# The last two experts one after the other instead of as a pair

## The chip, the cores and the metric

One NeuronCore of a Trainium2 chip runs the whole program. The metric is the device time of one execution in microseconds (us), given as a median of runs.

## What is computed

Two transformer blocks in float32 over T = 512 tokens of D = 1024 features. The change is in the last layer, a mixture of 16 experts in which each expert picks its own tokens, and in the norm behind it:

```python
def expert_choice_moe(h, w_router, w_gate, w_up, w_down):
    B, L, D = h.shape
    cap = EC_CAPACITY * L // N_EXPERTS                      # 64
    aff = jax.nn.softmax(h.astype(F32) @ w_router.astype(F32), axis=-1)
    gate, idx = lax.top_k(aff.transpose(0, 2, 1), cap)
    xs = jax.vmap(lambda hb, ib: hb[ib])(h, idx)
    a = jnp.einsum('becd,edf->becf', xs, w_gate)            # w_gate, w_up: (16, 1024, 2048)
    b = jnp.einsum('becd,edf->becf', xs, w_up)
    y = jnp.einsum('becf,efd->becd', jax.nn.silu(a) * b, w_down)
    y = y * gate.astype(y.dtype)[..., None]
    return jax.vmap(lambda yb, ib: jnp.zeros((L, D), yb.dtype).at[ib.reshape(-1)].add(
        yb.reshape(-1, D)))(y, idx)
...
        x = x + expert_choice_moe(rms_norm_2(x, norm2_g[i]), w_router[i], w_gate[i], w_up[i], w_down[i])
    return rms_norm_2(x, final_g)
```

An expert has 64 chosen tokens and 24 MB of weights, so the layer reads 384 MB.

## The kernel before

**Weights.** SyncE loads them in slabs of 2 MB into a ring of 8 places (`wring`), in the order of `EXPERT_SLABS`: 8 slabs of gate and up weights for an expert and 4 of down weights. SyncE waits, slab by slab and in order, until TensorE has read what lay in the place (`slab_free`, semaphore `w_read`). The experts go in pairs q = 0 to 7: up of 2q, up of 2q+1, down of 2q, down of 2q+1. A slab of "up" is one transfer of 256 rows of one matrix (two rows in a row for each partition), in expert 0 and 1 it is two transfers of 1 MB, one of gate and one of up, of every second row. The down weights of expert 15 come in smaller pieces: the columns 0 to 511 in four transfers of 1 MB, then two quarters of 256 columns, the last of which ends with two transfers of 512 KB.

**Products.** "Up" of an expert (line 1808) multiplies its 64 tokens by the gate and the up weights, the two on the left and the right 64 columns of the 128x128 array, side by side, and accumulates in the PSUM banks 0 to 3. In float32 each product is two records of the profile. ScalarE takes Silu (line 2174), VectorE multiplies (3269, `hrow`, semaphore `h_ready2`). When both experts of a pair are through, TensorE turns `hrow` round (line 1831, `hT`), and ScalarE copies that out of PSUM (2183). "Down" (1745) again works on two halves of the array side by side. ScalarE weighs its result by the affinities into `yrow` (2163): expert 2q in the partitions 0 to 63, expert 2q+1 in 64 to 127.

**Scatter.** `where` (1727) and `place` (3239) make the one-hot matrix `ohT` (slots x tokens) of a pair; `scatter` (1704) multiplies it by `yrow`, 8 products of 128x512, and VectorE adds each to `H` (3235). Each pair's scatter comes while a later pair is being worked on; that of pair 6 is in expert 14's "up", behind each two slabs. All small products use the PSUM banks 4 to 7 in turn, in the order of `moe_jobs`, and each waits until the bank's last user is drained.

**The end.** Expert 15's "down" is `last_rows` (1693) in three parts of the 1024 columns: 512, 256 and 256 wide (`LAST_PARTS`). After each part ScalarE weighs it (`last_weights`, 2194, two operations), TensorE scatters it for both experts (`last_scatter`, 1674, four products over all 128 partitions), VectorE adds to `H` (`add_rows`, 3235), and ScalarE squares the rows for the norm (2206). The code on TensorE in this order: part 0, the first half of part 1, scatter 0, the second half of part 1, three quarters of part 2, scatter 1, the last quarter of part 2, scatter 2. VectorE's order: for each of the four token tiles add part 0 and `gained` (3287: times the norm's gain); four adds of part 1; `early_means` (3291); four adds of part 2; `last_means` (3296); then for two tiles at a time a root on GpSimd (1060) with its refinement (3302 to 3305) and `late_rows` (3311), and SyncE stores the tiles.

## Time and profile before

| | |
|---|---|
| median of 3 runs | 1992.79 us (1992.77 to 1993.77) |
| the profiled execution's own time | 1992.86 us |
| its span, first to last instruction | 1991.0 us |
| busy in the span | TensorE 94%, VectorE 40%, ScalarE 19%, GpSimd 16% |
| DMA, 1700 to 1860 us | 428 GB/s |
| last two experts' "up", "down", final scatter and norm | 1864 to 1991 us |

The trace numbers time from the start of the span. The chain of work that ended last runs, from 1850 us on, over the landing of an "up" slab of expert 14 (1893 us) and of expert 15 (1933 us), then over TensorE up to 1978 us, and then over the final operations of VectorE and GpSimd.

### The profile page before, as it was taken

What the parts mean: (1) busy time and instruction counts of PE and PEld (TensorE: products, weight loads), DVE (VectorE), ACT (ScalarE), POOL (GpSimd) and SP (SyncE); (2) the same over time, 40 slices, a digit from 0 to 9 for tenths busy, and PEclk for the clock granted to TensorE, in tenths of its full rate; (3) what the DMA queues carried; (4) which work ended last, traced back from release to release, by engine and by line L of the source; (5) the groups of instructions that cost most, each with busy time, mean ns of one, the idle gap of its engine ahead of it and who ended that gap; (6) DMA issues with size and microseconds to landing.
All of it is one profiled execution on the core that took longest, in us unless ns stands there. A gap on an engine that the chain in (4) does not pass through costs nothing.

```text
span 1991.0 us, 21033 instructions
## 1 busy us (share of the span) xinstructions
PE 1879.3 (94%) x8306; PEld 988.6 (50%) x8306; DVE 791.7 (40%) x1703; ACT 387.9 (19%) x763; POOL 316.0 (16%) x399
## 2 busy tenths in 40 slices
PE   8999999999999999998999999899898999989987
PEld 3688854444656544867655434234342433434334
DVE  2456676652888566568555202011110201111013
ACT  1133341204655111013310101001000100100003
POOL 2433200002788010415200000000000000000000
PEclk9999999999999999999999999999999999999999
DMA  9033331112211431221637999999999999999996
GB/s 283 15 85 85 106 127 42 43 53 94 64 43 54 172 104 53 78 47 60 242 137 304 421 421 428 427 428 427 429 427 428 426 428 428 426 429 428 427 429 270
DMA packets 102016, 488.73 MB, mean 245 GB/s; under 512 B 5919, under 2 KB 53370, under 8 KB 76064
## 3 DMA queue, kind: packets, MB, share of 16 engines
q1 hardware_dynamic: 98448, 478.69, 60.0%
q0 software_dynamic: 3184, 8.58, 1.4%
q8 instruction: 67, 1.10, 0.2%
q14 instruction: 29, 0.24, 0.0%
q10 hardware_dynamic: 288, 0.11, 0.0%
HBM read 485.23 MB, written 2.38 MB: 245 GB/s over the span
## 4 chain that ended last, share of the span: by engine, by line
PE 56%; DMA 19%; DVE 6%; POOL 3%; issue 1%; ACT 1%; SPq 0%; DVEq 0%; POOLq 0%; ACTq 0%
DMA arena<-in_w_up 19%; PE bank L1116 11%; PE bank L1745 10%; PE bank L1808 8%; PE bank L1086 6%; PE bank L1123 3%; PE bank L1646 3%; PE bank L1544 2%; PE bank L1793 1%; PE bank L1776 1%; PE bank L1094 1%; PE bank L1492 1%; POOL arena L950 1%; PE bank L1831 1%; PE bank L1076 1%
## 5 line engine op out<-in xcount | busy, mean ns | idle before, releaser
L1808 PE MATMUL bank<-arena 128*64 128x512 f32 x1792 | 415.1, 620 | 70.3 <-DMA arena<-in_w_up 69.6
L1808 PEld LDWEIGHTS bank<-arena 128*64 128x64 f32 x1792 | 145.9, 142 | 338.7 <-issue 337.5
L1116 PE MATMUL bank<-arena 128*128 128x512 f32 x560 | 243.4, 593 | 0.6 <-ACT arena L1978 0.6
L3235 DVE TENSOR_TENSOR arena<-arena,bank 128x512 f32<-128x512 f32 (+1 forms) x68 | 42.9, 654 | 469.2 <-PE bank L1704 440.8
L1086 PE MATMUL bank<-arena 128*128 128x512 f32 x416 | 182.4, 594 | 0.2 <-DVE arena L2798 0.2
L1116 PEld LDWEIGHTS bank<-arena 128*128 128x128 f32 x560 | 105.3, 190 | 129.6 <-issue 128.1
L1060 POOL TENSOR_TENSOR small<-small 128x2 f32<-128x2 f32 x2 | 1.8, 920 | 928.6 <-DVE small L3296 928.6
L2174 ACT ACTIVATE arena<-bank,small 64x512 f32<-64x512 f32 x64 | 43.5, 682 | 524.1 <-issue 238.2
L1257 PE MATMUL bank<-arena 128*128 128x256 f32 x616 | 134.8, 380 | 0.0
L3269 DVE SCALAR_TENSOR_TENSOR arena<-bank,small,arena 64x512 f32<-64x512 f32 x64 | 47.6, 750 | 218.6 <-ACT arena L2174 215.7
L1257 PEld LDWEIGHTS bank<-arena 128*128 128x128 f32 x616 | 116.5, 190 | 18.0 <-issue 2.5
L1879 ACT ACTIVATE arena<-bank 128x512 f32<-128x512 f32 (+3 forms) x114 | 59.9, 530 | 332.8 <-PE bank L1086 60.4
L1086 PEld LDWEIGHTS bank<-arena 128*128 128x128 f32 x416 | 77.6, 190 | 93.9 <-issue 93.9
L1745 PE MATMUL bank<-arena,tab 128*64 128x512 f32 x480 | 106.0, 594 | 0.0
L1745 PE MATMUL bank<-arena 128*64 128x512 f32 x480 | 105.5, 592 | 0.0
L1123 PE MATMUL bank<-arena 128*128 128x256 f32 x448 | 98.1, 380 | 0.5 <-DVE arena L2272 0.5
L1123 PEld LDWEIGHTS bank<-arena 128*128 128x128 f32 x448 | 84.6, 190 | 13.6 <-DVE arena L2272 1.3
L1094 PE MATMUL bank<-arena 128*128 128x512 f32 x192 | 86.3, 605 | 0.8 <-DVE arena L2276 0.8
L1745 PEld LDWEIGHTS bank<-arena 128*64 128x64 f32 x480 | 34.5, 137 | 68.5 <-issue 68.5
L1745 PEld LDWEIGHTS bank<-arena,tab 128*64 128x64 f32 x480 | 33.8, 137 | 64.9 <-issue 64.0
L1646 PEld LDWEIGHTS bank<-arena 128*128 128x128 f32 x512 | 61.1, 196 | 8.5 <-issue 8.5
L851 POOL TENSOR_TENSOR small<-small 128x1 f32<-128x1 f32 x24 | 13.2, 550 | 327.8 <-DVE small L2242 327.8
(374 smaller groups left out, 2260.6 us busy)
## 6 DMA issues: line engine op xcount, KB each, us to landing
arena<-in_w_down SPq DMA_DIRECT2D x60, 2048.0 KB, 26.1
arena<-in_w_gate SPq DMA_DIRECT2D x56, 2048.0 KB, 26.5
arena<-in_w_up SPq DMA_DIRECT2D x56, 2048.0 KB, 30.0
arena<-in_w_gate SPq DMA_DIRECT2D x16, 1024.0 KB, 7.6
arena<-in_w_up SPq DMA_DIRECT2D x15, 1024.0 KB, 9.0
arena<-in_att_w_in SPq DMA_DIRECT2D x24, 512.0 KB, 7.3
arena<-in_rec_w_in SPq DMA_DIRECT2D x12, 1024.0 KB, 5.3
arena<-in_ple_w_gate SPq DMA_DIRECT2D x4, 2048.0 KB, 12.5
```

Source lines behind the costliest of these rows:

```text
L1086: mm = pe.matmul(bank[:, :], w[:, k, c:c + P], xT[:, k, :], start=(k == 0), stop=(k == KT - 1))
L1094: mm = pe.matmul(bank[:, 0:n], xT[:, k, P * i:P * i + P], w[:, k, c:c + n], start=(k == 0), stop=(k == kt - 1))
L1116: mm = pe.matmul(bank[:, :], x[:, k, :], w[:, k, :], start=(k == 0), stop=(k == 3))
L1123: mm = pe.matmul(strips(bank[:, c:c + 256]), w[:, k, :], x(k), start=(k == 0), stop=(k == 3))
L1257: mm = pe.matmul(bank[:, c:c + 256], w[:, k, :], x[:, k, :], start=(k == 0), stop=(k == 3))
L1646: mm = pe.matmul(bank[:, P * k:P * k + P], rows[:, i, 256 * kq + odd:256 * kq + 256:2], ohp[:, i, :], start=(i == 0), stop=(i == TT - 1))
L1745: mm = pe.matmul(bank[64 * half:64 * half + 64, :], hT[b][:, j, hidden(e)], wd[:, j, 512 * half:512 * half + 512], start=(b == 0 and j == ...
L1808: mm = pe.matmul(banks[f][64 * part:64 * part + 64, :], xe[:, k, CAP * (e % 2):CAP * (e % 2) + CAP], w[:, kk, 512 * f:512 * f + 512], star ...
L1879: act.activation(dst, bank[:, :] if src is None else src(bank), func, scale=scale).then_inc(by_act, 1)
L2174: act.activation(sil[f % 2][up, :], banks[f][gate, :], ACT.Silu, scale=affs[(e // 2) % 2][gate, 2 * (e % 2) + 1:2 * (e % 2) + 2]).then_inc ...
L3235: dve.tensor_tensor(H[:, i, c], H[:, i, c], moe.bank(("add", q, i, half))[:, 0:c.stop - c.start], ALU.add).then_inc(moe_dve, 1)
L3269: dve.scalar_tensor_tensor(hrow[up, f, :], banks[f][up, :], affs[(e // 2) % 2][up, 2 * (e % 2) + 1:2 * (e % 2) + 2], sil[f % 2][up, :], AL ...
```

## The change

The first seven pairs stay as they are. Experts 14 and 15 now go one after the other: up 14, down 14, up 15, down 15. Expert 15's "up" slabs are loaded like expert 1's: two transfers of 1 MB, gate and up, of every second row, free again one by one. Expert 14's rows are turned, multiplied, weighed and scattered alone, its scatter being done in expert 15's "up". Expert 15 gets its own one-hot matrix, held twice (in both halves of the partitions); its result is weighed into both halves of `yrow`, by ScalarE and VectorE, and in `last_scatter` the products of even and odd token tiles use the upper and the lower 64 rows of the array. VectorE's order at the end is another.

```diff
-EXPERT_ORDER = [(kind, 2 * q + n) for q in range(PAIRS) for kind in ("up", "down") for n in range(2)]
+EXPERT_ORDER = [(kind, 2 * q + n) for q in range(PAIRS - 1) for kind in ("up", "down") for n in range(2)]
+EXPERT_ORDER += [(kind, e) for e in (NE - 2, NE - 1) for kind in ("up", "down")]
+BY_ROW_BLOCK = (1, NE - 1)
...
-                elif kind == "up" and e == 1 and r < 7:
+                elif kind == "up" and e in BY_ROW_BLOCK and r < 7:
                     sp.wait_ge(w_read, FREED_EARLY[kind, e, r] + 8)
...
+            def scatter_14(i):
+                if i == 0:
+                    pe.wait_ge(*moe.drained(("y", NE - 2)))
+                    pe.wait_ge(*moe.drained(("where", PAIRS - 1)))
+                for half in range(2):
+                    bank = moe_bank(("add14", i, half))
+                    pe.matmul(bank[:, :], ohT[0:CAP, P * i:P * i + P], yrow[0:CAP, 512 * half:512 * half + 512], start=True, stop=True
+                              ).then_inc(moe_filled, 1)
+
+            def where_15():
+                bank = moe_bank(("where", PAIRS))
+                for n in range(2):
+                    mm = pe.matmul(bank[64 * n:64 * n + 64, :], ident[0:NE, NE - 1:NE].broadcast_to([NE, 64]), posT, start=True, stop=True)
+                mm.then_inc(moe_filled, 1)
+
             def last_scatter(part):
                 c = LAST_PARTS[part]
-                pe.wait_ge(last_weighted, part + 1)
+                pe.wait_ge(last_weighted, 2 * part + 2)
+                pe.wait_ge(last_weighted_low, 2 * part + 2)
...
                 for i in range(TT):
                     bank = moe_bank(("add", PAIRS - 1, i, part))
-                    pe.matmul(bank[:, 0:c.stop - c.start], ohT[:, P * i:P * i + P], yrow[:, c], start=True, stop=True).then_inc(moe_filled, 1)
+                    own = slice(64 * (i % 2), 64 * (i % 2) + 64)
+                    pe.matmul(bank[:, 0:c.stop - c.start], ohT_15[own, P * i:P * i + P], yrow[own, c], start=True, stop=True).then_inc(moe_filled, 1)
...
-                for k in range(KT if e == 1 else 0):
-                    w = expert_weights(SLAB_NUMBER["up", 1, k], 1, 2, FF)
-                    if k == 2:
+                for k in range(KT if e in BY_ROW_BLOCK else 0):
+                    w = expert_weights(SLAB_NUMBER["up", e, k], 1, 2, FF)
+                    if e == 1 and k == 2:
                         slots_turned()
+                    if e == NE - 1 and 2 <= k < 6:
+                        scatter_14(k - 2)
+                    if e == NE - 1 and k == 6:
+                        where_15()
...
+                own = slice(0, P) if e < NE - 2 else hidden(e)
                 for b in range(4):
                     pe.wait_ge(h_ready2, 4 * e + b + 1)
-                    bank = moe_bank(("hT", q, b))
+                    bank = moe_bank(("hT", PAIRS if e == NE - 1 else q, b))
                     for j in range(4):
-                        mm = pe.transpose(bank[:, P * j:P * j + P], hrow[:, b, j::4], ident)
+                        mm = pe.transpose(bank[:, P * j:P * j + own.stop - own.start], hrow[own, b, j::4], ident[own, own])
...
                 for c in range(2):
                     rows, at = slice(64 * c, 64 * c + 64), LAST_PARTS[part].start + width * c
-                    ins = act.activation(yrow[64:P, at:at + width], banks[part][rows, 0:width], ACT.Identity,
-                                         scale=affs[(PAIRS - 1) % 2][rows, 2:3])
-                ins.then_inc(last_weighted, 1)
+                    if c:
+                        act.wait_ge(last_weighted_low, 2 * part + 1)
+                    act.activation(yrow[64:P, at:at + width], banks[part][rows, 0:width], ACT.Identity,
+                                   scale=affs[(PAIRS - 1) % 2][rows, 2:3]).then_inc(last_weighted, 1)
...
+            def last_weights_low(part):
+                dve.wait_ge(last_products, part + 1)
+                width = 256 if part == 0 else 128
+                for c in (1, 0):
+                    rows, at = slice(64 * c, 64 * c + 64), LAST_PARTS[part].start + width * c
+                    if c == 0:
+                        dve.wait_ge(last_weighted, 2 * part + 1)
+                    dve.tensor_scalar(yrow[0:CAP, at:at + width], banks[part][rows, 0:width], affs[(PAIRS - 1) % 2][rows, 2:3],
+                                      None, ALU.mult).then_inc(last_weighted_low, 1)
+
+            last_weights_low(0)
             for i in range(TT):
                 add_rows(PAIRS - 1, i, 0)
-                gained(i)
+            last_weights_low(1)
             for i in range(TT):
                 add_rows(PAIRS - 1, i, 1)
-            early_means()
+            for i in range(2):
+                gained(i)
+            last_weights_low(2)
             for i in range(TT):
                 add_rows(PAIRS - 1, i, 2)
+            early_means()
+            for i in range(2, TT):
+                gained(i)
             last_means(0)
```

What this does to TensorE from the end of expert 14's "up" (the row on `places` is `where`) to the first part of expert 15's "down". Before:

```order
L1727 MATMUL bank<-places,tab 64x512 x2
L1808 MATMUL bank<-arena 64x512 x64
L1831 MATMUL bank<-tab,arena 128x128 x16
L1745 MATMUL bank<-arena,tab 64x512 x16
L1745 MATMUL bank<-arena 64x512 x16
L1693 MATMUL bank<-arena,tab 64x256 x16
```

After the change (line numbers of the changed kernel: 1761 is `where`, 1871 the turning, 1779 "down", 1831 expert 15's "up", 1689 `scatter_14`, 1695 `where_15`), first up to the first scatter:

```order
L1761 MATMUL bank<-places,tab 64x512 x2
L1871 MATMUL bank<-tab,arena 128x64 x16
L1779 MATMUL bank<-arena,tab 64x512 x16
L1779 MATMUL bank<-arena 64x512 x16
L1831 MATMUL bank<-arena 64x512 x16
L1689 MATMUL bank<-arena 128x512 x2
```

and to its end:

```order
L1689 MATMUL bank<-arena 128x512 x2
L1831 MATMUL bank<-arena 64x512 x8
L1695 MATMUL bank<-places,tab 64x512 x2
L1831 MATMUL bank<-arena 64x512 x16
L1871 MATMUL bank<-tab,arena 128x64 x16
L1727 MATMUL bank<-arena,tab 64x256 x16
```

Expert 14's "down" (the rows on 64x512 with `tab` and without) has moved ahead of expert 15's "up", which is cut by four scatters of two products (128x512, over 64 partitions) and by `where_15`, and the turning is there twice.

VectorE at the end of the program, from the last add of part 0 on. Before:

```order
L3235 TENSOR_TENSOR arena<-arena,bank 128x512
L3287 TENSOR_TENSOR arena<-arena,row 128x512
L3235 TENSOR_TENSOR arena<-arena,bank 128x256 x4
L3291 SCALAR_TENSOR_TENSOR small<-small 128x4
L3235 TENSOR_TENSOR arena<-arena,bank 128x256 x4
L3296 TENSOR_TENSOR small<-small 128x2
```

After (3372 is `last_weights_low`, 3278 `add_rows`, 3338 `gained`, 3342 `early_means`, 3347 `last_means`):

```order
L3372 TENSOR_SCALAR arena<-bank,small 64x256 x2
L3278 TENSOR_TENSOR arena<-arena,bank 128x512 x4
L3372 TENSOR_SCALAR arena<-bank,small 64x128 x2
L3278 TENSOR_TENSOR arena<-arena,bank 128x256 x4
L3338 TENSOR_TENSOR arena<-arena,row 128x512 x2
L3372 TENSOR_SCALAR arena<-bank,small 64x128 x2
L3278 TENSOR_TENSOR arena<-arena,bank 128x256 x4
L3342 SCALAR_TENSOR_TENSOR small<-small 128x4
L3338 TENSOR_TENSOR arena<-arena,row 128x512 x2
L3347 TENSOR_TENSOR small<-small 128x2
```

VectorE now weighs before each part's adds; two `gained` stand between the adds of part 1 and the weighing of part 2, and two between the adds of part 2 and `last_means`.

## Rows read from the trace of the kernel before

**Rows 1.** the page: its first line, the span of the profiled execution

```profile
span 1991.0 us, 21033 instructions
```

**Rows 2.** chosen stretches: start:end, length, busy of each engine, clock, DMA share, GB/s

```profile
1100.00:1105.00 5.00, 4.50 (x24) 1.54 (x20) 2.86 (x4) 2.29 (x4) 0.00 (x0) 1.00 1.01 426
1900.00:1942.00 42.00, 34.98 (x139) 12.67 (x138) 6.73 (x10) 3.52 (x6) 0.00 (x0) 0.92 1.01 430
1942.00:1978.00 36.00, 35.97 (x288) 20.75 (x287) 8.16 (x14) 10.18 (x25) 0.00 (x0) 1.00 0.73 304
```

**Rows 3.** waits of TensorE from 1861 us on: total us, times, longest

```profile
PE bank L1808 <- DMA arena<-in_w_up: 10.5, 7, 2.7
```

**Rows 4.** the timeline of TensorE, 1861 to 1944 us: start, length, instructions, idle before

```profile
1893.08 7.09 PE L1808 MATMUL bank<-arena 128*64 128x512 f32 x32 [0.79 <-DMA arena<-in_w_up]
1900.10 1.98 PE L1704 MATMUL bank<-arena 128*128 128x512 f32 x4
1902.01 1.07 PE L1727 MATMUL bank<-places,tab 16*64 16x512 f32 x4
...
1923.27 7.09 PE L1808 MATMUL bank<-arena 128*64 128x512 f32 x32 [1.01 <-DMA arena<-in_w_up]
1933.06 8.78 PE L1808 MATMUL bank<-arena 128*64 128x512 f32 x32 [2.71 <-DMA arena<-in_w_up]
1941.78 2.37 PE L1831 MATMUL bank<-tab,arena 128*128 128x128 f32 x16
```

**Rows 5.** the timeline of TensorE, 1944 to 1981 us

```profile
1944.08 7.09 PE L1745 MATMUL bank<-arena,tab 128*64 128x512 f32 x32
...
1957.86 3.62 PE L1693 MATMUL bank<-arena,tab 128*64 128x256 f32 x32
...
1966.87 3.70 PE L1674 MATMUL bank<-arena 128*128 128x512 f32 x8
1970.50 1.97 PE L1693 MATMUL bank<-arena 128*64 128x128 f32 x32
...
1975.02 1.99 PE L1674 MATMUL bank<-arena 128*128 128x256 f32 x8
...
1978.87 1.99 PE L1674 MATMUL bank<-arena 128*128 128x256 f32 x8 [0.83 <-ACT arena L2194]
```

**Rows 6.** the timeline of SyncE: issues of expert 15 up, slab 6, and of the last piece

```profile
1900.20 0.33 SPq L836 DMA_DIRECT2D arena<-in_w_gate  x1
...
1947.04 3.32 SPq L832 DMA_DIRECT2D arena<-in_last_quarters  x1
```

**Rows 7.** DMA issues at 1900 and at 1947 us: count, KB each, us to landing

```profile
arena<-in_w_gate SPq DMA_DIRECT2D x1, 2048.0 KB, 27.8
...
arena<-in_last_quarters SPq DMA_DIRECT2D x1, 512.0 KB, 25.3
```

**Rows 8.** the timeline of VectorE, 1900 to 1983 us

```profile
1902.84 2.99 DVE L3269 SCALAR_TENSOR_TENSOR arena<-bank,small,arena 64x512 f32<-64x512 f32 x4
...
1968.82 0.69 DVE L3287 TENSOR_TENSOR arena<-arena,row 128x512 f32<-128x512 f32 x1
...
1975.75 1.72 DVE L3235 TENSOR_TENSOR arena<-arena,bank 128x256 f32<-128x256 f32 x4 [2.26 <-PE bank L1674]
...
1979.68 1.65 DVE L3235 TENSOR_TENSOR arena<-arena,bank 128x256 f32<-128x256 f32 x4
1981.27 0.16 DVE L3296 TENSOR_TENSOR small<-small 128x2 f32<-128x2 f32 x1
```

**Rows 9.** the timeline of ScalarE, 1978 to 1982 us

```profile
1978.08 0.73 ACT L2194 ACTIVATE arena<-bank,small 64x128 f32<-64x128 f32 x2 [0.16 <-PE bank L1693]
...
1980.73 0.42 ACT L2206 ACTIVATE arena<-arena 128x256 f32<-128x256 f32 x1
```

**Rows 10.** the timeline of TensorE at 100 and at 766 us

```profile
99.97 2.43 PE L1282 MATMUL bank<-arena 64*128 64x128 f32 x16 [0.72 <-DVE arena L2306]
...
766.35 3.71 PE L1424 MATMUL bank<-arena 64*128 64x512 f32 x8
```

More of the change, by code:

```diff
@@ L369, with transfers, landed @@
 for _kind, _e, _r in EXPERT_SLABS:
-    if (_kind == "up" and _r < 6 and _r % 2 == 1) or (_kind == "down" and _r < 3) or (_kind, _e) == ("up", 1) and _r < 7:
+    if (_kind == "up" and _r < 6 and _r % 2 == 1) or (_kind == "down" and _r < 3) or (_kind == "up" and _e in BY_ROW_BLOCK and _r < 7):
         FREED_EARLY[_kind, _e, _r] = len(FREED_EARLY) + 1
+def transfers(n):
+    kind, e, _ = EXPERT_SLABS[n]
+    return 2 if kind == "up" and e in (0, *BY_ROW_BLOCK) else 1
+def landed(n):
+    return 16 * sum(transfers(m) for m in range(n % WRING, n + 1, WRING))
 def moe_jobs():
@@ L403, in moe_jobs @@
             yield ("y", 2 * q + 1), "act"
+    for i in range(TT):
+        for half in range(2):
+            yield ("add14", i, half), "dve"
+    yield ("where", PAIRS), "dve"
+    for b in range(4):
+        yield ("hT", PAIRS, b), "act"
     for part in range(3):
@@ L821, in _ @@
                 dst = cut(wring[n % WRING], *shape)
-                if n < 2 * WRING - 1:
+                if transfers(n) == 2:
                     for part in range(2):
@@ L1628, in expert_weights @@
             def expert_weights(n, *shape):
-                extra = 1 + (n % WRING < WRING - 1 and n >= WRING)
-                pe.wait_ge(w_loaded[n % WRING], 16 * (n // WRING + 1 + extra))
+                pe.wait_ge(w_loaded[n % WRING], landed(n))
                 return cut(wring[n % WRING], *shape)
@@ L1679, in last_rows @@
                     if part == 0:
+                        pe.wait_ge(*moe.drained(("hT", PAIRS, b)))
                         slab_, late = len(EXPERT_SLABS) - 4 + b // 2, b % 2
@@ L1798, in _ @@
                         mm.then_inc(w_read, 1)
-                for kq in range(4 if e > 1 else 0):
+                for kq in range(4 if 1 < e < NE - 1 else 0):
                     wg = expert_weights(SLAB_NUMBER["up", e, 2 * kq], 2, FF)
@@ L1821, in _ @@
                         where(q)
[L1822 removed]
+                    if e < NE - 2:
+                        continue
                 if q + 1 < PAIRS:
@@ L1836, in _ @@
             pe.wait_ge(h_ready2, 4 * NE)
-            for b in range(4):
-                pe.wait_ge(*moe.drained(("hT", PAIRS - 1, b)))
             last_rows(0, range(4))
@@ L3260, in _ @@
                             add_rows(PAIRS - 2, i, half)
+                if e == NE - 1:
+                    for i in range(TT):
+                        for half in range(2):
+                            c = slice(512 * half, 512 * half + 512)
+                            dve.wait_ge(moe_filled, moe.nth(("add14", i, half)))
+                            dve.tensor_tensor(H[:, i, c], H[:, i, c], moe.bank(("add14", i, half))[:, :], ALU.add).then_inc(moe_dve, 1)
+                    dve.wait_ge(moe_filled, moe.nth(("where", PAIRS)))
+                    dve.tensor_scalar(ohT_15, moe.bank(("where", PAIRS))[:, :], slot_of, None, ALU.is_equal).then_inc(moe_dve, 1)
                 for f in range(4):
```

28 lines of the change are left out of this document (16 added, 12 removed).

## The prediction, written before the changed kernel ran

> **What bounds the kernel now.** I read the page's span first [rows 1], then the busy time by stretches. From 1900 to 1942 us the DMA engines are busy all the time (share 1.01, 430 GB/s) while TensorE has 34.98 of 42 us; from 1942 to 1978 us it is the other way round: TensorE 35.97 of 36 us, and the stream of weights runs out (share 0.73) [rows 2]. So the layer is bound by the stream of weights, and only its last 36 us by TensorE. The waits say the same: from 1861 us on TensorE waited 10.5 us in 7 pieces for "up" slabs, the longest 2.7 us [rows 3]. The timeline shows how the two halves join. Expert 15's "up" waits for each two slabs, with 1.01 and 2.71 us idle before the last two groups, and after the longer pause its 32 records take 8.78 us instead of 7.09 because the granted clock has fallen [rows 4]. The last "up" group ends at 1933.06 + 8.78 = 1941.84, "down" of expert 14 begins at 1944.08 and that of expert 15 at 1957.86 [rows 5]. The last piece of weights was issued at 1947.04 and needed 25.3 us [rows 6, 7]: it lands at 1972.3. TensorE comes to it behind the scatter that begins at 1975.02 and takes 1.99 us [rows 5]. So at the end TensorE is 4.7 us behind the weights. That lag is what the change can win at most, since bytes and stream are the same.
>
> Then the tail: last scatter 1978.87, adds from 1979.68 to 1981.33, `last_means` at 1981.27 [rows 5, 8], and from there a chain of small operations and a store that the change leaves alone.
>
> **The stream after the change.** The slabs keep their places in the stream; only their names change. Places 1 to 4 after expert 14's "up" are now its "down", and 5 to 12 are expert 15's "up". The slab in place 7 was slab 6 of expert 15's "up", issued at 1900.20 and landed 27.8 us later, at 1928.0 [rows 6, 7]; now slab 2 is there. Places in the ring come free when TensorE has read them, as before or earlier: by the steps below the last four are read between 1923.6 and 1939, where before the last piece was issued at 1947 [rows 6], and each is free over 25 us before its new content has to land. So I cost waits for a free place at nothing; the queued slabs cover them. Expert 15's "up" in transfers of 1 MB: the stretch 1100 to 1105 us, where expert 1's come so, moved 426 GB/s against 430 [rows 2], 1% of 39 us, 0.4 us over all eight, 0.1 to 0.2 us at place 7. I take 0.2, with 0 and 1 as bounds.
>
> **TensorE, step by step.** (a) Expert 14's last multiplication of `hrow` ends at 1902.84 + 2.99 = 1905.83 [rows 8]. Four turnings behind it cost 0.6 us (16 took 2.37 [rows 4]) and "down" 13.78 us, from 1944.08 to 1957.86 [rows 5]: 1920.2. Slabs 0 and 1 of "up" are 32 records, 6.86 us, which is half of those 13.78 us without the change of form at their ends: 1927.2. This is 0.8 us before slab 2 lands. So up to there the stream still rules, and the clock doesn't fall, as the pause is shorter than the 1.01 us after which 32 records kept their 7.09 us [rows 4].
>
> (b) From 1928.2 on TensorE no longer keeps up. A slab costs 3.43 us (half of 6.86) and brings two scatter products. Those are 128x512 over 64 partitions. Nothing in the last layer shows this form; at 766 us 8 such records, all on the same half, take 3.71 us, as long as 8 over all 128 partitions (3.70) [rows 5, 10]. So a half-filled array saves nothing, and two products, 4 records, cost 1.7 us, plus the change between forms: 1966.87 to 1970.50 are 3.63 us for 8 records of 0.43, 0.2 more; and 1893.08 to 1900.10 are 7.02 instead of 6.86 [rows 4, 5]. I take 0.25 for each interruption. A slab with a scatter: 5.4 us, where the stream brings one in 4.9 (place 7 to 12, from 2 MB at 428 to 430 GB/s). Four of them 21.6, then `where_15` (1.07 [rows 4], with its change of form 1.1) and two slabs 6.9: 1928.2 + 29.6 = 1957.8.
>
> Here a rule of the Trainium skill speaks against the change: TensorEngine Tiling, section Tiling Modes, says that a change of tiling mode drains the engine. What is drained at a group's end shows in its length: 7.09 us for 32 records whose spacings make 6.86. At 0.23 for each of the ten changes of form in expert 15's "up" it would be 2.3 us instead of my 1.3, and the end 1996.5. I stay with the spacings, which were measured across such changes.
>
> (c) Before, from the end of "up" (1941.84) to "down" (1944.08) 2.24 us went by for Silu, multiplication and the last turnings. That stays; four narrower turnings save at most 0.2: expert 15's "down" begins at 1959.9, 2.0 us later than before.
>
> (d) From there before 17.16 us went by to the scatter of part 1 (1957.86 to 1975.02 [rows 5]). In it the scatter of part 0 took 3.63. Now products of odd and even tiles lie on different halves of the rows. At 100 us the profile has that form: 16 records on two halves, of 128 to 512 columns, in 2.43 us [rows 10]; one after the other they would take 4.3 (1280 columns four times over, at 0.43 us for 512). So pairs run side by side, and the scatter costs 1.9 instead of 3.63. Scatter of part 1 begins at 1959.9 + 15.4 = 1975.3: 0.3 us **later** than before. All that was won, the pauses of 1.01 and 2.71 us and the 1.7 us of lost clock among it, is spent on scattering twice.
>
> **The tail.** (e) Before, 3.85 us lay between the scatters of parts 1 and 2 (1975.02 to 1978.87). TensorE alone would now need 1.0 us less. But VectorE has become part of the path: adds from 0.73 us after the scatter's start for 1.72 us, two `gained` of 0.69, then its two weighings, with ScalarE's second between them (about 0.26, 0.37 and the handing over, 0.2) [rows 8, 9]; the 0.26 is an estimate from the 256 wide adds, 4 in 1.65. That is 0.73 + 1.72 + 1.38 + 0.83 = 4.7 us: 0.8 later than before, and 1.1 in all. TensorE would be ready 2.5 us earlier, so this pause is open; if the clock falls in it, as after the pause of 2.71 us, the last scatter costs 0.4 us more. I take 0.
>
> (f) From the last scatter to `last_means` it was 2.40 us, with the adds one behind the other (4 in 1.65), so faster products bring nothing. Now `early_means` (0.2) and two `gained` (1.4) stand between: 4.0. ScalarE's squares of the first two tiles, for which `last_means` waits too, are ready when the adds are (1980.73 + 0.42, and a short read of the sum) [rows 9]; they don't hide it.
>
> Sum: 0.3 + 0.8 + 1.6 = **2.7 us later**. The profiled execution took 1992.86 us, 0.07 more than the median, so 1995.5.
>
> **The rivals.** *Pairs don't run side by side.* Then the scatters of parts 0 and 1 cost 1.7 and 1.0 us more. The first is on the path in full; the second ends behind VectorE's adds anyway, at most 0.3. Time 1995.5 + 1.7 to 2.0 = 1997.4, which is 0.23% slower than before. For it: nothing in the last layer shows the form; against it: the products at 100 us. It decides when a pair's two starts lie more than half a product, 0.2 us, apart. With it goes a fallen clock in expert 15's "up" (3.4 us at half clock cost the 1.7 us seen [rows 4]) and slower weighings; together 20 in 100 for more than 1996.8. The same page, section Performance Considerations, PSUM Bottleneck, says that tiling speeds up TensorE and not the emptying of PSUM. If the adds of part 0 (4 of 0.69) held the next work up, the gain of the pairs would be gone and the time this rival's; but banks 4 to 7 aren't wanted again before part 1, over 6 us later, so of the 20 in 100 it has 3.
>
> *TensorE keeps up after all,* with scatters hidden in the pauses. Then the last weights rule: the piece before the last lands 1.2 us before 1972.3, its products need 0.9, so the scatter of part 1 starts at 1972.0, 3.0 us before the old time, and the tail's 2.4 are added: 1992.2, no change. Against it: 5.4 per slab against 4.9. For it: interruptions may cost less than 0.25. A chance of 12 in 100 for below 1993.8. Faster by more than 4 us it can't become in this way; that needs the stream itself to end sooner: 4 in 100.
>
> *The stream suffers* from 16 small transfers instead of 8, or from a late place. Up to 3 us it would be hidden behind TensorE's lag, then each us counts: 1996 to 1999: 4 in 100, half of it above 1996.8, the rest within the forecast's bounds.
>
> **The numbers.** The bound of a measurable difference is 0.2%, 4.0 us: 1988.8 to 1996.8. The forecast (1993.8 to 1996.8) has 62 in 100, TensorE keeping up 12, slower than 1996.8 by either way 22, faster 4. So faster 0.04, no difference 0.74, slower 0.22. Range 1992.2 to 1998.0: from the rival in which TensorE keeps up to serial pairs with a fallen clock (1997.4 + 0.4).
>
> **What the new profile would show.** Right: "up" of expert 15 with hardly a wait for weights behind slab 2, and its end near 1957.8; scatter records of part 0 in pairs at nearly one time, 1.9 us in all; VectorE's adds, `gained` and weighing without a gap before the last scatter, near 1980; `last_means` near 1984. Wrong: waits for weights in slabs 3 to 7; single scatter records 0.43 us apart; a last scatter that starts at once behind the last products; GB/s below 420 between 1900 and 1960. The sum would be most wrong by (b), in which each of 0.1 us for an interruption counts four times.

## The result, and the profile after

| | before | after |
|---|---|---|
| time, us, median of six runs each, taken side by side | 1993.53 (1992.77 to 1994.41) | 1998.63 (1996.97 to 2002.85) |
| ratio, with its 95% interval | | 1.0025 [1.0015, 1.0035] |
| profiled execution, time and span, us | 1992.86 and 1991.0 | 1998.83 and 1997.0 |
| granted clock of TensorE, mean | 0.987 | 0.984 |

The change makes the kernel 5.1 us slower. I had forecast 2.7 us, within what can't be measured; the time lies outside my range. The two profiled executions are 6.0 us apart; 1 us of this is made before the first changed instruction, as the next rows show.

Where the time went is read best against one event that both kernels have, the landing of the last piece of weights. It is the last issue of SyncE and its way to landing. The first fence is SyncE's timeline, the second the table of DMA issues from 1948 to 1950 us (count, KB each, median us to landing; the last of the two took 24.2):

```profile
1949.11 2.14 SPq L850 DMA_DIRECT2D arena<-in_last_quarters  x1
```

```profile
arena<-in_last_quarters SPq DMA_DIRECT2D x2, 512.0 KB, 24.6
```

So the last piece lands at 1973.3, where it was 1972.3 before [rows 6, 7]. That 1 us was there already before the first changed instruction: the last slab of expert 14's "up" was used at 1894.19 and not at 1893.08 [rows 4], in a stretch that both kernels have alike. The stream itself didn't suffer. From the last landing on I split the end in two: the *lag*, until the scatter of part 1 starts, and the *tail*, from there to the end of the span.

| us | before | after | forecast for after |
|---|---|---|---|
| lag: last landing to scatter of part 1 | 2.7 | 6.4 | 3.0 |
| tail: scatter of part 1 to end | 16.0 | 17.4 | 18.4 |
| sum | 18.7 | 23.8 | 21.4 |

The lag is the miss. The chain that ended last shows where it is made (start, length, what):

```profile
1862.96 31.10 DMA arena<-in_w_up
1894.05 0.14 issue
1894.19 7.09 PE bank L1846 x32
...
1905.51 1.43 DVE arena L3320 x2
1906.97 0.76 DVE arena L3282
1907.73 0.14 issue
1907.87 0.71 PE bank L1871 x4
1908.59 16.79 PE bank L1779 x64
1925.37 6.87 PE bank L1831 x32
1932.24 1.91 PE bank L1689 x4
```

The weights leave the chain at 1894.05 and never come back; from there on it goes through VectorE to the turnings of expert 14 (L1871), and then through TensorE without a pause, past "down" (L1779), "up" of expert 15 (L1831) and the scatter of expert 14 (L1689). In the kernel before, "up" of expert 15 still waited 2.71 us for a slab at 1933 [rows 4]. TensorE's timeline of the same place (start, length, instructions, idle time before):

```profile
1904.76 1.36 PE L1871 MATMUL bank<-tab,arena 64*128 64x64 f32 x8 [0.57 <-DVE arena L3320]
1906.33 0.69 PE L1871 MATMUL bank<-tab,arena 64*128 64x64 f32 x4 [0.21 <-DVE arena L3320]
1907.87 0.71 PE L1871 MATMUL bank<-tab,arena 64*128 64x64 f32 x4 [0.85 <-DVE arena L3282]
1908.52 9.99 PE L1779 MATMUL bank<-arena,tab 128*64 128x512 f32 x32
```

and by stretches (busy time of each engine, then granted clock, DMA share, GB/s):

```profile
1904.00:1907.60 3.60, 2.24 (x14) 1.66 (x12) 3.43 (x5) 2.40 (x5) 0.00 (x0) 1.00 0.98 414
1907.60:1914.40 6.80, 6.53 (x18) 2.27 (x20) 0.12 (x1) 0.38 (x1) 0.00 (x0) 0.50 1.01 422
1914.40:1925.00 10.60, 10.60 (x52) 3.51 (x50) 0.00 (x0) 0.00 (x0) 0.00 (x0) 1.00 1.01 421
```

Two things stand here. The turnings of expert 14 come in four groups and wait each time: for `hrow`, and before the last group 0.85 us for VectorE's `place` (L3282), which empties the PSUM bank that this group goes to and which VectorE does only behind its four multiplications. And from 1907.6 on, inside the last of these three pauses (1.63 us in all), the granted clock is 0.50 (1.2 GHz) for 6.8 us, so that 32 records of "down" take 9.99 us instead of the 7.09 of [rows 5]. The Trainium skill, "TensorE: Matmul & The Clock Gate", section A second HAM failure mode: psum-queue depth-cycling, tells of a kernel that goes through PSUM banks in turn and whose TensorE is idle for short times between groups of matmuls, often enough that the clock falls again and again. The trace agrees as far as that there are three short waits here, the last one for a bank, and the clock falls in that last one.

Then the rest of TensorE's way, and the end of VectorE's, in one timeline each:

```profile
1932.17 1.98 PE L1689 MATMUL bank<-arena 64*128 64x512 f32 x4
1934.08 3.65 PE L1831 MATMUL bank<-arena 128*64 128x512 f32 x16
1937.66 1.98 PE L1689 MATMUL bank<-arena 64*128 64x512 f32 x4
...
1962.17 2.32 PE L1871 MATMUL bank<-tab,arena 64*128 64x64 f32 x16
1964.42 3.67 PE L1727 MATMUL bank<-arena,tab 128*64 128x256 f32 x32
...
1973.23 1.99 PE L1707 MATMUL bank<-arena 64*128 64x512 f32 x8
...
1979.66 1.13 PE L1707 MATMUL bank<-arena 64*128 64x256 f32 x8
...
1983.88 1.13 PE L1707 MATMUL bank<-arena 64*128 64x256 f32 x8 [2.06 <-ACT arena L2238]
```

```profile
1980.40 1.41 DVE L3278 TENSOR_TENSOR arena<-arena,bank 128x256 f32<-128x256 f32 x4 [1.36 <-PE bank L1707]
1981.73 1.28 DVE L3338 TENSOR_TENSOR arena<-arena,row 128x512 f32<-128x512 f32 x2
1983.05 0.73 DVE L3372 TENSOR_SCALAR arena<-bank,small 64x128 f32<-64x128 f32 x2
1984.58 1.41 DVE L3278 TENSOR_TENSOR arena<-arena,bank 128x256 f32<-128x256 f32 x4 [0.81 <-PE bank L1707]
1985.91 0.15 DVE L3342 SCALAR_TENSOR_TENSOR small<-small 128x4 f32<-128x4 f32 x1
1986.10 1.29 DVE L3338 TENSOR_TENSOR arena<-arena,row 128x512 f32<-128x512 f32 x2
1987.32 0.15 DVE L3347 TENSOR_TENSOR small<-small 128x2 f32<-128x2 f32 x1
```

The landing of slab 2's second half, from SyncE's timeline and the table of DMA issues:

```profile
1901.68 0.43 SPq L844 DMA_DIRECT2D arena<-in_w_up  x1
```

```profile
arena<-in_w_up SPq DMA_DIRECT2D x1, 1024.0 KB, 26.9
```

TensorE comes to slab 2 of expert 15's "up" at 1932.17, 3.6 us behind its landing (1901.68 + 26.9 = 1928.6), and it needs 5.49 us for each slab with two scatter products (1937.66 - 1932.17), where the stream brings one in 5.0. What it is late at slab 2 it can't win back.

### The profile page after: what moved, and what is told of

The parts are those of the page before. It is cut to its first block, busy times and chain, and to the rows that moved or that the text cites. A ratio compares the mean times of both kernels' runs of the same rounds, so it can differ in the third digit from the quotient of the medians.

```text
span 1997.0 us, 21139 instructions
## 1 busy us (share of the span) xinstructions
PE 1889.3 (95%) x8342; PEld 990.2 (50%) x8342; DVE 798.1 (40%) x1718; ACT 388.7 (19%) x767; POOL 316.1 (16%) x399
## 4 chain that ended last, share of the span: by engine, by line
PE 58%; DMA 17%; DVE 7%; POOL 3%; issue 1%; ACT 1%; SPq 0%; DVEq 0%; POOLq 0%; ACTq 0%
DMA arena<-in_w_up 17%; PE bank L1134 11%; PE bank L1779 11%; PE bank L1846 7%; PE bank L1104 6%; PE bank L1141 3%; PE bank L1663 3%; PE bank L1831 3%; PE bank L1562 2%; PE bank L1810 1%; PE bank L1112 1%; PE bank L1510 1%; POOL arena L968 1%; PE bank L1871 1%; PE bank L1094 1%
## 5 line engine op out<-in xcount | busy, mean ns | idle before, releaser
L1846 PE MATMUL bank<-arena 128*64 128x512 f32 x1664 | 385.5, 620 | 61.9 <-DMA arena<-in_w_up 61.9
L1846 PEld LDWEIGHTS bank<-arena 128*64 128x64 f32 x1664 | 135.2, 142 | 311.4 <-issue 311.4
L1779 PE MATMUL bank<-arena,tab 128*64 128x512 f32 x480 | 108.9, 607 | 0.0
L1779 PE MATMUL bank<-arena 128*64 128x512 f32 x480 | 105.5, 592 | 0.0
L1779 PEld LDWEIGHTS bank<-arena 128*64 128x64 f32 x480 | 34.4, 137 | 68.6 <-issue 68.6
L1779 PEld LDWEIGHTS bank<-arena,tab 128*64 128x64 f32 x480 | 34.4, 140 | 67.2 <-issue 66.2
```

Source lines behind the costliest of these rows:

```text
L1779: mm = pe.matmul(bank[64 * half:64 * half + 64, :], hT[b][:, j, hidden(e)], wd[:, j, 512 * half:512 * half + 512], start=(b == 0 and j == ...
L1846: mm = pe.matmul(banks[f][64 * part:64 * part + 64, :], xe[:, k, CAP * (e % 2):CAP * (e % 2) + CAP], w[:, kk, 512 * f:512 * f + 512], star ...
```

## The experiments

Two theories stood against each other. **A:** the lag is made at the turnings of expert 14, by the pauses and the low clock behind them, and stays because the scatter in "up" of expert 15 takes TensorE's reserve. **B:** it is made by the changes of form and the double scatter, and the turnings don't matter. The second half of A, that the scatter keeps the lag, was put in words only before run 9. A third question was the tail, where VectorE's `gained` stand on the path. All times are medians of 5 to 11 runs, the ratio is to the kernel before, run beside them on the same chip. The changed kernel itself ran only in the first comparison and the others on three chips, so two rows are compared by their ratios: 0.001 is 2.0 us. Most of the steps between rows are smaller than their intervals; they rest on lag and tail, which are from one profiled execution each. Each kernel is the changed one with the edit named.

| run | edit to the changed kernel | us | ratio, 95% interval | lag | tail |
|---|---|---|---|---|---|
| before | | | 1 | 2.7 | 16.0 |
| after | none | 1998.63 | 1.0025 [1.0015, 1.0035] | 6.4 | 17.4 |
| 1 | unread products in the pauses | 2000.92 | 1.0038 [1.0026, 1.0050] | 6.8 | 17.4 |
| 2 | slots looked up early | 1997.49 | 1.0021 [1.0012, 1.0030] | 4.1 | 17.4 |
| 3 | 1 and 2 | 1999.93 | 1.0032 [1.0020, 1.0044] | 9.8 | 17.4 |
| 4 | `gained` in VectorE's waits | 1997.75 | 1.0016 [1.0008, 1.0025] | 5.2 | 16.2 |
| 5 | pairs one after the other | 2001.45 | 1.0037 [1.0024, 1.0051] | 6.5 | 18.0 |
| 6 | 2, and `hrow` before the last adds | 1996.54 | 1.0018 [1.0009, 1.0026] | 2.9 | 17.4 |
| 7 | 6 and 4 | 1995.75 | 1.0011 [1.0002, 1.0020] | 4.5 | 16.2 |
| 8 | 7, and scatter products spread | 1993.64 | 0.9999 [0.9991, 1.0008] | 1.5 | 16.2 |
| 9 | sequence alone, one scatter for both | 1994.82 | 1.0005 [0.9996, 1.0013] | 3.0 | 16.0 |
| 10 | 9 and 6 | 1995.20 | 1.0007 [0.9998, 1.0016] | 3.0 | 16.0 |
| 11 | scatter products spread alone | 1999.82 | 1.0029 [1.0018, 1.0041] | 6.6 | 17.4 |

**Run 1, unread products in the pauses.** Behind each of the first three groups of expert 14's turnings TensorE does 2, 2 and 5 products more, which nothing reads, so that it isn't idle:

```diff
                     mm.then_inc(moe_filled, 1)
+                    if e == NE - 2:
+                        for _ in range((2, 2, 5)[b] if b < 3 else 0):
+                            pe.matmul(banks[0][:, 0:256], ident, poolw[:, 0:256], start=True, stop=True)
```

> The changed kernel, with 2, 2 and 5 products of 128x256 that nobody reads, written to PSUM bank 0 behind expert 14's first, second and third group of turnings, so that TensorE isn't idle in the pauses before its 'down'. Nothing of the result changes. Theory A (the granted clock falls in the pauses of expert 14's turnings, and its 'down' then runs its first half in 9.99 instead of 7.09 us, with TensorE from there on the bound): the clock stays at its full level through 'down' of expert 14, its first 32 records take 7.1 us, and the time falls by 2.5 to 3 us against the change, to about 1996 where the change has 1998.6. Theory B (the loss is the doubled scatter work in expert 15's 'up', and the clock costs nothing since the stream of weights would have ruled there anyway): the first half of 'down' is faster but the end moves by under 1 us, because TensorE then waits for the weights.

The clock stayed at full speed (1.00 from 1904 to 1928 us), and both groups of "down" took their 7.09 and 7.04 us, as TensorE's timeline of this run shows:

```profile
1908.28 1.13 PE L1875 MATMUL bank<-poolw,tab 128*128 128x256 f32 x4
1909.34 0.69 PE L1871 MATMUL bank<-tab,arena 64*128 64x64 f32 x4
1909.96 2.43 PE L1875 MATMUL bank<-poolw,tab 128*128 128x256 f32 x10
1912.31 0.69 PE L1871 MATMUL bank<-tab,arena 64*128 64x64 f32 x4
1912.93 7.09 PE L1779 MATMUL bank<-arena,tab 128*64 128x512 f32 x32
```

But the products were too many: 18 records, 4.5 us, where the pauses behind the first group had been about 1.1 us. They cost more than the 2.9 us that the full clock gave back. So filling the pauses kept the clock, but nothing was won by it: the lag is 6.8 us, the time rose by 2.6 us (by the ratios; the intervals overlap) where theory A had it fall by 2.5 to 3. What the run shows of theory A is only its first step: with the second and third pause filled and the first one, 0.57 us, left open, the clock doesn't fall.

**Run 2, the slots looked up early.** `where` of the last pair and `place` are done in "up" of expert 14, behind the first tile's scatter, into a buffer of its own, so that the last group of turnings finds its bank empty:

```diff
                         scatter(PAIRS - 2, tiles=(kq,))
+                        if kq == 0:
+                            where(PAIRS - 1)
...
                             add_rows(PAIRS - 2, i, half)
+                        if i == 0:
+                            place(PAIRS - 1)
```

> The changed kernel with pair 7's one-hot matrix made during expert 14's 'up' (behind the first of pair 6's four scatters) in a buffer of its own, so that the last group of expert 14's turnings no longer waits for VectorE to drain that PSUM bank, and 1.1 us of TensorE work lie in a pause for weights. Theory A: the last group of turnings starts 1 us sooner, 'down' of expert 14 begins 1.5 to 2 us sooner; if the clock still falls, 1.5 us are won, and if the shorter pause keeps it up, 4 us. Theory B: under 1 us.

The wait for L3282 is gone, but `where` no longer covers the time in which VectorE makes `hrow`, and one pause of 1.57 us stands there:

```profile
1906.31 1.36 PE L1877 MATMUL bank<-tab,arena 64*128 64x64 f32 x8 [1.57 <-DVE arena L3328]
1907.87 1.36 PE L1877 MATMUL bank<-tab,arena 64*128 64x64 f32 x8 [0.21 <-DVE arena L3328]
1909.16 8.78 PE L1783 MATMUL bank<-arena,tab 128*64 128x512 f32 x32
```

The clock fell again, this time for 3.4 us. The lag is 2.3 us shorter. The ratio is 0.04% (0.8 us) lower than the changed kernel's, less than the two intervals can tell apart.

**Run 3, both.** The edits of runs 1 and 2 together.

> Both edits before: one-hot matrix early and the unread products in the pauses. Theory A: 'down' of expert 14 starts 1.5 us sooner than in the change and runs at full clock, so slab 2 of expert 15's 'up' is waited for again; the end comes 3 to 3.5 us sooner than in the change, near 1995.3. Theory B: under 1 us.

The profiled execution, at 2003.72 us the slowest of five, shows the largest lag of all: the clock fell after the 1.57 us pause in spite of the unread products behind it, and these themselves ran at 0.50 for 6.8 us (10 records in 4.17 us instead of 2.43). "Down" began at 1916.30 only. Unread products behind a pause didn't undo it here; in run 1 they had stood in place of two of the three. The expectation, 1995.3, was missed by 4.6 us. The other four runs took 1999.7 to 2000.0, so this lag isn't theirs.

**Run 4, `gained` in VectorE's waits.** In the tail VectorE waits for ScalarE's weighing; two of the four `gained` go there and behind it, one between the last weighing and the last adds, one behind `last_means`:

```diff
+                        if meanwhile is not None:
+                            gained(meanwhile)
                         dve.wait_ge(last_weighted, 2 * part + 1)
...
-            last_weights_low(1)
+            last_weights_low(1, 0)
+            gained(1)
...
-            for i in range(2):
-                gained(i)
             last_weights_low(2)
+            gained(2)
...
-            for i in range(2, TT):
-                gained(i)
             last_means(0)
+            gained(3)
```

> The changed kernel with VectorE's four 'gained' operations moved into its waits at the end: the first between its two weighings of part 1, the second behind them, the third behind the weighings of part 2, the fourth between the first last_means and last_roots, where VectorE waits for GpSimd's root. Theory A's second half (VectorE's order costs 0.4 us before and 1.0 us behind the last scatter, and a little more is to be had): the last scatter starts about 0.9 us sooner after the scatter of part 1, last_means follows it after 2.2 us instead of 3.44, and the time falls by 2 us against the change. Theory B (the tail only waits for TensorE): no more than 0.5 us.

The tail fell from 17.4 to 16.2 us, near the 16.0 of before: 1.2 us, where I had expected 2. (The lag, 5.2 instead of 6.4, has nothing to do with the edit: the clock was low for 3.4 us behind the turnings in this execution, not for 6.8.) The same 16.2 stands in runs 7 and 8, which have the edit too. So what I charged to the tail was real, and it is a matter of VectorE's order, not of the two scatters.

**Run 5, pairs one after the other.** All products of `last_scatter` on the same half of the array:

```diff
-                    own = slice(64 * (i % 2), 64 * (i % 2) + 64)
+                    own = slice(64, P)
```

> The changed kernel with all products of the last scatter on the upper rows of the array, so that no pair can run side by side (expert 15's rows then come from the wrong half for every other tile: half of its rows are scattered wrongly). Nothing else changes. By the changed kernel's profile, 8 records in 1.99 us in place of 3.7: the scatter of part 0 takes 1.7 us more and lies in full on TensorE's path; the one of part 1 is 1 us longer and partly hidden behind the adds (up to 0.3). Expected +1.7 to +2.0 us, 2000.5. If the pairs were no gain (VectorE's adds or the emptying of PSUM rule): no difference from the changed kernel.

In one point the expectation is mistaken: both halves of `yrow` and of the one-hot matrix hold expert 15's rows, so the products on one half give the same result. TensorE's timeline of this run:

```profile
1977.93 3.70 PE L1707 MATMUL bank<-arena 64*128 64x512 f32 x8
```

The scatter of part 0, four products (8 records), takes 3.70 us instead of 1.99, the full 1.7 us on TensorE's path. The lag is 6.5 and not 8.1 because in this execution the clock was low for 3.4 us only behind the turnings, which gives the 1.6 us back. The ratio is 0.12% (2.4 us) above the changed kernel's, and the intervals overlap; the rows settle it. This execution was the slowest of its five, 2005.84 us, since its last weights landed at 1979.6, 6.4 us later than in the changed kernel's, for a reason that I didn't look for; lag and tail leave that out.

**Run 6, `hrow` before the last adds.** Run 2, and in addition VectorE does the four multiplications of expert 14's `hrow` before it adds the last tile of pair 6 (1.4 us), so that the turnings wait for nothing:

```diff
-                    for i in range(TT):
+                    for i in range(TT - 1):
                         for half in range(2):
                             add_rows(PAIRS - 2, i, half)
...
+                if e == NE - 2:
+                    for half in range(2):
+                        add_rows(PAIRS - 2, TT - 1, half)
```

> The changed kernel, with the look-up of expert 15's slots for the pair (where, 0.6 us) moved into expert 14's up with a buffer of its own, as in the run before, and with VectorE's order changed: it does the four multiplications of expert 14's hrow before it adds the last tile of pair 6 (1.4 us of adds). TensorE then has nothing to wait for before the turnings but the multiplications themselves. Theory A (the 3.7 us of lag behind the last landing come from the pauses around expert 14's turnings and from the low clock that follows them): down of expert 14 begins 1.5 us or more sooner than in the changed kernel against the end of its up, at full clock from the start; the scatter of part 1 begins about 3 us behind the last landing instead of 6.4, and the time is about 3 us lower, near 1995.5. If the clock falls all the same, only the pause is gained: 1997. Theory B (ten changes of form in expert 15's up and the double scatter cost the time, the turnings don't matter): no more than 0.9 us lower, since the lag is made later.

TensorE's timeline, from the turnings of expert 14 on:

```profile
1904.36 2.13 PE L1877 MATMUL bank<-tab,arena 64*128 64x64 f32 x16
1906.42 7.09 PE L1783 MATMUL bank<-arena,tab 128*64 128x512 f32 x32
...
1920.20 3.60 PE L1835 MATMUL bank<-arena 128*64 128x512 f32 x16
1924.89 3.65 PE L1835 MATMUL bank<-arena 128*64 128x512 f32 x16 [1.08 <-DMA arena<-in_w_up]
1929.86 0.69 PE L1693 MATMUL bank<-arena 64*128 64x512 f32 x1 [1.32 <-DMA arena<-in_w_up]
```

No pause, no fall of the clock, and TensorE waits for weights again at slabs 1 and 2. The lag fell from 6.4 to 2.9 us, 3.5 us, with all changes of form and both scatters still there. Theory B had no more than 0.9 for this. Of the 3.5 us some 1.2 to 1.7 hang on the changed kernel's profiled execution having the long low stretch: with the same turnings and a low stretch of 3.4 us the lag of run 4 is 5.2. By the ratios the time fell by 1.4 us, and the intervals overlap, so it is the lag that speaks against B and not the time. Two of the eleven runs were at 2000.6 and 2001.0; of the kernel before, beside them, three of 28 lay at 1997.0 to 1998.7, so such runs aren't this kernel's alone.

**Run 7, runs 6 and 4 together.**

> The run before, with the two gained of each pair of tiles moved into VectorE's waits of the last chain (behind its first weighing of part 1, and between the adds of part 1 and 2). Theory A: the two gains add up, 3 us from the turnings and 1.2 us from the tail: about 1994.3, within 0.1% of the kernel before. If the turnings are nothing (theory B): about 1997.5, as the tail alone.

1.8 us over the kernel before, and its interval just excludes no difference. The lag of this execution, 4.5 us instead of the 2.9 of run 6, has one cause that a row shows: after the same pause of 1.32 us ahead of slab 2 the clock fell here for 3.4 us and not in run 6 (a stretch of run 7):

```profile
1931.00:1934.40 3.40, 3.40 (x12) 0.96 (x10) 0.30 (x1) 0.00 (x0) 0.00 (x0) 0.51 1.03 424
```

**Run 8, scatter products spread.** Run 7, with expert 14's eight scatter products ahead of the waits for slabs 1 to 6 (1, 1, 2, 1, 1, 2 of them), where TensorE has pauses to fill, instead of behind the waits for slabs 2 to 5:

```diff
+                    if e == NE - 1 and 1 <= k < 7:
+                        scatter_14((0, 0, 1, 2, 4, 5, 6)[k], (0, 1, 1, 2, 1, 1, 2)[k])
+                    if e == NE - 1 and k == 7:
+                        where_15()
                     w = expert_weights(SLAB_NUMBER["up", e, k], 1, 2, FF)
```

> The run before, with expert 14's eight scatter products issued ahead of the waits for slabs 1 to 6 of expert 15's up (1, 1, 2, 1, 1, 2 of them) instead of behind the waits for slabs 2 to 5, so that they fill the pauses in which TensorE waits for weights. If TensorE, no longer late from the turnings, waits for slabs 1 and 2, two products (0.9 us, and one change of form more) are done in those pauses: 0.5 to 1.3 us lower than the run before, near 1993.5, the same as the kernel before. If TensorE is late at slab 1 already, the place of the products can't matter and the time is that of the run before or up to 0.5 us higher, for two more changes of form.

Its timeline shows both products in the places where run 6 had pauses:

```profile
1923.87 1.12 PE L1694 MATMUL bank<-arena 64*128 64x512 f32 x2
1925.03 3.65 PE L1836 MATMUL bank<-arena 128*64 128x512 f32 x16
1928.61 1.12 PE L1694 MATMUL bank<-arena 64*128 64x512 f32 x2
```

The lag is 1.5 us, less than before the change, and the time is that of the kernel before (0.9999). By lag and tail the 5.1 us are accounted for: 3.5 us at the turnings (run 6), 1.2 in VectorE's order of the tail (run 4), 1.4 in the place of the scatter products (run 8 against run 6), less 1.0 by which lag and tail of run 8 are shorter than those of before. That last 1.0 us isn't shown as a gain: the times are equal, and in run 8's profiled execution the last weights landed at 1974.6, 2.2 us later than in that of before.

**Run 9, the sequence alone.** Experts 14 and 15 in sequence, with all pauses at the turnings left in, but one scatter for both over 128 rows and the tail of before:

```diff
-                    if e == NE - 1 and 2 <= k < 6:
-                        scatter_14(k - 2)
-                    if e == NE - 1 and k == 6:
-                        where_15()
...
-                    own = slice(64 * (i % 2), 64 * (i % 2) + 64)
-                    pe.matmul(bank[:, 0:c.stop - c.start], ohT_15[own, P * i:P * i + P], yrow[own, c], start=True, stop=True).then_inc(moe_filled, 1)
+                    pe.matmul(bank[:, 0:c.stop - c.start], ohT[:, P * i:P * i + P], yrow[:, c], start=True, stop=True).then_inc(moe_filled, 1)
```

> One part of the change alone: the last two experts in sequence, with expert 15's up one slab at a time and expert 14's turnings and down in front of it, but one scatter for both experts over 128 rows in the three parts, with ScalarE's weighing and VectorE's order of the kernel before. The pauses at expert 14's turnings stay. Theory A and its supplement (the lag from the turnings is only lasting because expert 14's scatter takes away the 1.5 us that TensorE gains on the stream with every slab): TensorE is late at slab 2 by about 3.6 us, as in the changed kernel, but gains 1.5 us on each slab and waits for weights again from slab 5 on; the scatter of part 1 begins 3.43 + 2.2 + 17.16 - 19.6 = 3.2 us behind the last landing (2.7 before, 6.4 in the changed kernel); the tail is that of before, 16.0. Time +0.5 us to the kernel before, 1994.5, not measurably different. If instead the sequence itself (pauses, low clock, single slabs) makes all of the 5 us, it stays at 1998.

TensorE's timeline of expert 15's "up":

```profile
1929.77 12.61 PE L1822 MATMUL bank<-arena 128*64 128x512 f32 x58
1943.54 3.65 PE L1822 MATMUL bank<-arena 128*64 128x512 f32 x16 [1.16 <-DMA arena<-in_w_up]
1948.52 3.65 PE L1822 MATMUL bank<-arena 128*64 128x512 f32 x16 [1.33 <-DMA arena<-in_w_up]
```

The clock fell behind the turnings here too, for 6.8 us as in the changed kernel, and "down" began at 1908.6. TensorE comes to slab 2 at 1931.9, 3.3 us behind its landing, nearly as late as in the changed kernel (3.6). But at 3.43 us a slab against 4.98 of the stream it has caught up at slab 5, and waits again. The lag is 3.0 us, the time not measurably that of before. So the loss at the turnings alone costs nothing, and the scatter in "up" alone doesn't make the lag either (run 6): for those 3.5 us each needs the other.

**Run 10, runs 9 and 6 together.** Its last scatter reads the one-hot matrix of the pair before, so that the last pair's rows go to wrong places; the work is the same.

> The run before, with the look-up of slots in expert 14's up and VectorE's hrow multiplications ahead of the last adds, as in the run that took the pauses away. By theory A and its supplement the lag that this takes away would have been caught up anyway: the same time as the run before, 1994.5, though down of expert 14 begins 1.5 us or more sooner. If pauses at the turnings cost their time whatever comes behind: 3 us less, 1991.5.

"Down" began at 1908.5 with the stream 2 us later than in run 9, at full clock, and every slab of expert 15's "up" from 2 on was waited for, 1.3 us each. Lag, tail and time are those of run 9. Where TensorE can catch up, repairing the turnings is worth nothing.

**Run 11, the scatter products spread alone.**

> The changed kernel with expert 14's scatter products ahead of the waits for slabs 1 to 6 (1, 1, 2, 1, 1, 2), and nothing else: pauses at the turnings and the tail as they are. TensorE is then late at slab 1 already and has no pauses to fill: no gain, 1998.6, or 0.5 us more for the two further changes of form. If the 2.1 us that the run with all three edits won over the one with two came from the place of the products alone, and not from the pauses that they fill: 1996.5.

0.2 us more lag than the changed kernel, a time 0.04% higher relative to before, inside the intervals. So the place of the products is worth something only where there are pauses for them, as in run 8.

## Why the prediction was wrong

**The step that failed** is (a): "So up to there the stream still rules, and the clock doesn't fall, as the pause is shorter than the 1.01 us after which 32 records kept their 7.09 us." I let "down" of expert 14 begin 0.6 us behind the last multiplication of `hrow` and run for 13.78 us. The runs put two things in its place. The last turnings (four records) wait also for `place`, since their bank held `where`, and so "down" began 1.6 us behind the last multiplication (1906.94 to 1908.52), 1.0 more than I had; I hadn't followed the wait for the bank. And the clock: I compared one pause of before with the longest new one, but there are three new ones, and the clock fell in every profiled execution in which they stood open (after, runs 4, 5, 9 and 11) or in which one of 1.57 us stood in their place (runs 2 and 3), for 3.4 or 6.8 us; in the changed kernel "down" took 16.7 us (1908.52 to 1925.21), 2.9 more than my 13.78. With 0.1 us more in slabs 0 and 1 this is 4.0 us, where the step had 0.8 us of room at slab 2 by my count (0.9 if its own sum is done right, 1920.2 + 6.86 = 1927.1; 0.4 by this execution's landings). I had TensorE start slab 2 by 0.2 us behind its landing, and it was 3.6: the 3.4 us of difference are those by which the lag was missed, since (b) to (d) nearly kept their sizes.

**(b)** held in its mechanism: 5.49 us a slab against my 5.4, and a slab from the stream each 4.98 us (run 9) against my 4.9. The spacings give 1.91 us for four records of 0.43, and 3.58 for sixteen of 0.215, which is 0.34 us for each interruption and not 0.25; over five of them 0.4 us. My rival price, 0.23 us for each of ten changes, would have made it 0.46 each. The trace lies between: 0.17 a change. That a change of tiling mode drains the engine is what the Trainium skill says, TensorEngine Tiling, section Tiling Modes; the trace agrees as far as that each change cost time.

**(c)** held: 2.25 us from the first turning to "down" of expert 15 (1962.17 to 1964.42), behind an "up" that ends at 1962.2.

**(d)** held, and with it the faith in the pairs: 8 records in 1.99 us, 3.70 with the pairs taken apart (run 5), and 15.24 us from "down" to the scatter of part 1 (1964.42 to 1979.66), where I had 15.4. The rival of serial pairs is refuted; its time, 1997.4, was nearer than my forecast, by another mechanism.

**(e) and (f)** held in kind, and both were too dear: 4.22 us between the two last scatters, not 4.7, and 3.44 from the last to `last_means`, not 4.0. VectorE's adds had 4 in 1.41 us instead of my 1.65 to 1.72: the products now come two at a time, so the adds no longer wait for them one by one. That this is TensorE's doing shows in run 5, where the four adds of part 1 take 1.72 us again. I had written that faster products bring nothing there.

**The stream** had no part in it: places in the ring came free in time, the DMA engines were busy all the time (share 1.01) up to 1962 us, and from the last slab of expert 14's "up" to the last landing it was 79.2 us after and 79.4 before.

The rival in which TensorE keeps up didn't come about; run 8 shows what it needed: turnings without pauses, scatter products in the waits for slabs, and VectorE's order of the tail. Then there is no change to the kernel before, as that rival had it.

## What to carry over

When work is put in front of a stretch in which TensorE follows a stream, count its reserve at the first slab and ask what takes it: here 3.3 us of lateness were free in a stretch with 1.5 us of reserve a slab (run 9), and 3.6 cost 3.4 us of lag in one with none (the changed kernel). For a moved step follow every wait it can have, those for its PSUM bank too, and look at what the engine that empties the bank does first: the order of VectorE's work ahead of the turnings was worth 3.5 us of lag (run 6), ten changes of form 1.7. A second piece of work in a stream-bound stretch belongs ahead of the waits, if there are waits to fill: in run 8 it took 1.4 us off the lag, in run 11, with no waits there, nothing.

## What the runs showed of the hardware

- Three pauses of 0.57, 0.21 and 0.85 us around small turnings (64x64) went with half clock, from inside the last of them or just behind it, in every one of the five profiled executions that had them, where in the kernel before one pause of 1.01 us ahead of full-size products was not. The low stretch was 6.8 us long in three of these (after, runs 9 and 11) and 3.4 in two others (runs 4 and 5) with the same instructions. This is 1.7 us of time. It can't be all of the spread of the changed kernel's runs, 1996.97 to 2002.85 us; what makes the rest stays open, and beside the later runs the kernel before too had single ones at up to 1998.80.
- A pause of 1.3 us ahead of a slab was followed by half clock once (run 7) and not in run 6, nor at the nine pauses of 1.2 to 1.3 us in runs 9 and 10.
- Two products on different halves of the rows, 64 rows each, ran side by side: four of 64x512 (8 records) in 1.99 us, 3.70 on one half.
